# Convolving two channel tiles on TensorE instead of one in a Conformer and ConvFFN layer

## The diff under test

Tiles 4 and 6 are convolved on TensorE, with 21 taps each, and VectorE has six tiles with 117 taps; ScalarE's products are 89 instead of 94. The places of gatings, shift and squares in the order of ScalarE and VectorE are changed, and so is the order of tiles in the statistics, which now ends with tile 6. The diagonal matrices are two loads, of 1,344 KB each. The 9 fillers in the statistics are gone, and the warm-up ahead of the first projection has 9 fillers instead of 16; the 13 after the statistics stay. The first eight w_down tiles are loaded as the w_out slots come free, no longer in turn with w_up tiles. The integers from which the fillers' operand is made lie in the diag buffer.

```diff
-PE_TILE, PE_TAPS = 6, 23
+PE_TILES, PE_TAPS = (4, 6), 21
...
-    FIRST_TAPS = (18, 19, 18, 19, 18, 19, PE_TAPS, 20)
+    FIRST_TAPS = (19, 20, 19, 20, PE_TAPS, 19, PE_TAPS, 20)
...
-    PRODUCTS_BEFORE = (0, 6, 19, 31, 44, 56, 69, 77)
-    SQUARES_AFTER = (83, 89)
-    GLU_AT = {0: {16: 1}, 1: {15: 2}, 2: {13: 3}, 3: {11: 4}, 4: {8: 5}, 5: {6: 6}}
+    PRODUCTS_BEFORE = (0, 6, 19, 30, 40, 50, 58, 65)
+    SQUARES_AFTER = (70, 80)
+    SQUARED_LATE = (5, 4, 7, 6)
+    PE_OUT_AFTER = 84
+    GLU_AT = {0: {16: 1}, 1: {15: 2}, 2: {9: 3, 18: 4}, 3: {13: 5}, 5: {4: 6, 15: 7}}
...
-    LOAD_COLS, LOADS, KEEP_WARM, KEEP_WARM_CONV, KEEP_WARM_IN = 512, 16, 13, 9, 4
+    LOAD_COLS, LOADS, KEEP_WARM, KEEP_WARM_IN = 512, 9, 13, 4
...
-    SHIFT_PRODUCT = 66
-    SHIFTED_LATE, SHIFT_AT = 5, (5, 11)
-    STATS = (0, 1, 2, 3, 4, 5, 6, 7)
+    SHIFT_PRODUCT = 52
+    SHIFTED_LATE, SHIFT_AT = 4, (5, 11)
+    STATS = (0, 1, 2, 3, 5, 4, 7, 6)
...
-            sp.dma_start(diag[:, :, :].rearrange("p j c -> p (j c)"), diag_in).then_inc(diag_loaded, 16)
+            sp.wait_ge(spread_ready, 1)
+            for n in range(len(PE_TILES)):
+                sp.dma_start(diag[:, n].rearrange("p j c -> p (j c)"), diag_in[n]).then_inc(diag_loaded[n], 16)
...
-            for p in range(NP):
-                if p < SMALL:
-                    sp.wait_ge(out_done, p + 1)
-                else:
-                    sp.wait_ge(wd_lo_ready, p - SMALL + 1)
+            for p in range(SMALL):
+                sp.wait_ge(out_done, p + 1)
                 load_small(KT + p, w_down[p])
+            for p in range(NP - SMALL):
                 if p + BIG < NP:
                     sp.wait_ge(up_v, p + 1)
                     load_big(KT + BIG + p, w_up[p + BIG])
+                sp.wait_ge(wd_lo_ready, p + 1)
+                load_small(KT + SMALL + p, w_down[p + SMALL])
...
             load_table(ACT.Sqrt)
-            for c in range(SHIFTED_LATE + 1, KT):
-                if c == PE_TILE:
-                    a.wait_ge(pe_conv, 1)
-                    s.activation(vT[:, c, :], ps[:, B_PECONV, 0:TC], ACT.Identity, bias=col("dw_b", c)).then_inc(pe_conv_out, 1)
+            for c in SQUARED_LATE[2:]:
+                if c in PE_TILES:
+                    pe_out(c)
                 square(c, c + 1)
...
                 for c in STATS:
                     start, stop = c == STATS[0], c == STATS[-1]
-                    if c == PE_TILE:
-                        keep_busy(KEEP_WARM_CONV)
...
-            pe.wait_ge(diag_loaded, 16)
-            pe.wait_ge(glu_ready, PE_TILE + 1)
-            for j in range(PE_TAPS):
-                mm(ps[:, B_PECONV, 0:TC], diag[:, j, :], uT[:, PE_TILE, j:j + TC], start=(j == 0), stop=False)
             pe.wait_ge(ident_ready, 1)
-            pe.wait_ge(part_shifted, 1)
-            mm(ps[:, B_PECONV, 0:TC], ident[:, :], pe_part[:, :], start=False, stop=True).then_inc(pe_conv, 1)
+            pe.wait_ge(glu_ready, PE_TILES[-1] + 1)
+            for n, c in enumerate(PE_TILES):
+                bank = ps[:, B_PECONV[n], 0:TC]
+                pe.wait_ge(diag_loaded[n], 16)
+                for j in range(PE_TAPS):
+                    mm(bank, diag[:, n, j, :], uT[:, c, j:j + TC], start=(j == 0), stop=False)
+                pe.wait_ge(part_shifted, n + 1)
+                mm(bank, ident[:, :], pe_part[:, n, :], start=False, stop=True).then_inc(pe_conv, 1)
             pe.wait_ge(shift_ready, 1)
             stats()
             keep_busy(KEEP_WARM)
```

More of the change, by code:

```diff
@@ L44, in conformer_ffn_core @@
     EARLY = at["dw"]
-    FIRST_TAPS = (18, 19, 18, 19, 18, 19, PE_TAPS, 20)
-    DVE_TILES = tuple(c for c in range(KT) if c != PE_TILE)
+    FIRST_TAPS = (19, 20, 19, 20, PE_TAPS, 19, PE_TAPS, 20)
+    DVE_TILES = tuple(c for c in range(KT) if c not in PE_TILES)
     POOL_SUMS = [0]
@@ L85, in conformer_ffn_core @@
     HALVES = (slice(0, KT // 2), slice(KT // 2, KT))
-    B_GATE, B_A, B_STAT, B_PECONV = 0, 2, 7, 0
+    B_GATE, B_A, B_STAT, B_PECONV = 0, 2, 7, (0, 2)
     B_IDLE = 5
@@ L118, in conformer_ffn_core @@
         pool_sum = sb("pool_sum", [P, 2, TC])
-        pe_part = sb("pe_part", [P, TC])
+        pe_part = sb("pe_part", [P, len(PE_TILES), TC])
         neg_shift = sb("neg_shift", [P, TC])
@@ L125, in conformer_ffn_core @@
         ident = sb("ident", [P, P])
-        counts = sb("counts", [P, LOAD_COLS], mybir.dt.int32)
         spread = sb("spread", [P, LOAD_COLS], F32R)
@@ L130, in conformer_ffn_core @@
         unread = sb("unread", [P, 1])
-        diag = sb("diag", [P, PE_TAPS, P])
+        diag = sb("diag", [P, len(PE_TILES), PE_TAPS, P])
+        counts = diag[:, 0, 0:LOAD_COLS // P, :].rearrange("p j c -> p (j c)").bitcast(mybir.dt.int32)
         big = sb("big", [P, BIG, 2, KT, P])
@@ L159, in conformer_ffn_core @@
         ones_ready, ident_zero, ident_ready = sem("ones_ready"), sem("ident_zero"), sem("ident_ready")
-        diag_loaded = sem("diag_loaded")
+        diag_loaded = [sem(f"diag_loaded{n}") for n in range(len(PE_TILES))]
         counts_ready, spread_ready = sem("counts_ready"), sem("spread_ready")
@@ L193, in conv_slot @@
             return ps[:, B_CONV[n % 2], e * 256:e * 256 + TC]
-        shifted_ready, squared = {PE_TILE: (pe_conv_out, 1)}, {}
+        shifted_ready = {c: (pe_conv_out, n + 1) for n, c in enumerate(PE_TILES)}
         for n, c in enumerate(DVE_TILES):
             shifted_ready[c] = (shifted, 1) if c < SHIFTED_LATE else (dve_conv, n + 1)
-        for c in range(KT):
-            squared[c] = max(c - SHIFTED_LATE + 2, 1)
+        squared = {c: 1 for c in range(SHIFTED_LATE)}
+        for n, c in enumerate(SQUARED_LATE):
+            squared[c] = n + 2
         def up_tile(p, half):
@@ L244, in _ @@
             g = nc.gpsimd
-            g.iota(counts[:, :], pattern=[[7919, LOAD_COLS]], base=-4194304, channel_multiplier=40503).then_inc(counts_ready, 1)
+            g.iota(counts, pattern=[[7919, LOAD_COLS]], base=-4194304, channel_multiplier=40503).then_inc(counts_ready, 1)
             g.memset(ones[:, :], 1.0 / D).then_inc(ones_ready, 1)
@@ L266, in _ @@
                     else:
[L267 to L270, removed]
+                        if c in PE_TILES:
+                            dst = pe_part[:, PE_TILES.index(c), :]
+                        else:
+                            n = DVE_TILES.index(c)
+                            if n >= 2:
+                                pool.wait_ge(dve_conv, n - 1)
+                            dst = pool_sum[:, n % 2, :]
                         ins = g.tensor_tensor(dst, pool_acc[:, 0, :], pool_acc[:, 1, :], ALU.add)
@@ L273, in _ @@
                 number += count
-                if c == PE_TILE:
+                if c in PE_TILES:
                     pool.wait_ge(shift_ready, 1)
                     pool.wait_ge(pool_tap, POOL_SUMS[c + 1])
-                    g.tensor_tensor(pe_part[:, :], pe_part[:, :], neg_shift[:, :], ALU.add).then_inc(part_shifted, 1)
+                    part = pe_part[:, PE_TILES.index(c), :]
+                    g.tensor_tensor(part, part, neg_shift[:, :], ALU.add).then_inc(part_shifted, 1)
             pool.wait_ge(h2_ready, KT)
@@ L347, in square, with pe_out @@
                 s.activation(sq[:, first:end, 0:TC], vT[:, first:end, :], ACT.Square).then_inc(v_squared, 1)
+            def pe_out(c):
+                n = PE_TILES.index(c)
+                a.wait_ge(pe_conv, n + 1)
+                s.activation(vT[:, c, :], ps[:, B_PECONV[n], 0:TC], ACT.Identity,
+                             bias=col("dw_b", c)).then_inc(pe_conv_out, 1)
             a.wait_ge(taps_loaded, 16)
@@ L359, in _ @@
                     if number == SQUARES_AFTER[1]:
-                        square(SHIFTED_LATE, SHIFTED_LATE + 1)
+                        square(SQUARED_LATE[0], SQUARED_LATE[0] + 1)
+                    if number == PE_OUT_AFTER:
+                        pe_out(SQUARED_LATE[1])
+                        square(SQUARED_LATE[1], SQUARED_LATE[1] + 1)
             load_table(ACT.Sqrt)
-            for c in range(SHIFTED_LATE + 1, KT):
-                if c == PE_TILE:
-                    a.wait_ge(pe_conv, 1)
-                    s.activation(vT[:, c, :], ps[:, B_PECONV, 0:TC], ACT.Identity, bias=col("dw_b", c)).then_inc(pe_conv_out, 1)
+            for c in SQUARED_LATE[2:]:
+                if c in PE_TILES:
+                    pe_out(c)
                 square(c, c + 1)
@@ L420, in _ @@
             dve.wait_ge(counts_ready, 1)
-            v.tensor_scalar(spread[:, :], counts[:, :], 0.6180339, None, ALU.mult).then_inc(spread_ready, 1)
+            v.tensor_scalar(spread[:, :], counts, 0.6180339, None, ALU.mult).then_inc(spread_ready, 1)
             def square(tiles):
@@ L782 @@
     dw = np.asarray(cm_dw)[0].reshape(taps, kt, P).transpose(2, 1, 0)
-    diag = np.zeros((P, PE_TAPS, P), np.float32)
-    diag[np.arange(P), :, np.arange(P)] = dw[:, PE_TILE, :PE_TAPS]
```

(5 more changed lines are left out.)

## The program it belongs to

```python
def conformer_conv_module(h, w_in, b_in, dw, dw_b, ln_g, ln_b, w_out, b_out):
    u = h @ w_in + b_in
    a, g = jnp.split(u, 2, axis=-1)
    u = a * jax.nn.sigmoid(g)
    u = causal_dwconv(u, dw, dw_b)                 # 31 taps, each channel by itself
    u = jax.nn.silu(layernorm(u, ln_g, ln_b))
    return u @ w_out + b_out

def conv_ffn(h, w_up, dw, dw_b, w_down):
    u = causal_dwconv(h @ w_up, dw, dw_b)          # 3 taps
    g, v = jnp.split(u, 2, axis=-1)
    return (jax.nn.silu(g) * v) @ w_down

def reference(x, ...):                             # one layer, D = 1024, D_FF = 2816, SEQ = 1024
    h = rmsnorm(x, norm_mix)
    x = x + conformer_conv_module(h, ...)
    return x + conv_ffn(rmsnorm(x, norm_ffn), ...)
```

## The kernel as it stood

| | before |
|---|---|
| median of 3 runs | 195.04 us (194.46 to 195.08) |
| profiled execution | 194.37 us, span 192.3 us (slowest core) |
| TensorE, VectorE, ScalarE, GpSimd busy | 185.4, 114.7, 109.0, 89.7 us |
| chain that ended last | TensorE 95%, VectorE 2%, ScalarE 1% |
| taps on VectorE, products on ScalarE | 131 taps of 7 tiles, 94 products |
| diag load | 1,472 KB |
| granted TensorE clock, mean of each core | 0.999 to 1.000 |
| HBM read | 49.60 MB |

### One profiled run, no edit

The page is one execution under the profiler, slowest core; times in us unless marked ns, Lnnn a source line. Parts: engine busy times, 40 slices in busy tenths (PEclk is TensorE's granted clock), DMA queues, the critical chain, the costliest instruction groups (busy, mean ns, idle before and its releaser), DMA issues.

```text
span 192.3 us, 3914 instructions; the slowest of 8 cores (191.0 to 192.3 us)
## 1 busy us (share of the span) xinstructions
PE 185.4 (96%) x1382; PEld 176.4 (92%) x1382; DVE 114.7 (60%) x347; ACT 109.0 (57%) x273; POOL 89.7 (47%) x119
## 2 busy tenths in 40 slices
PE   5999999999999999999979999999999999999993
PEld 4899999999998999999969999999999999999981
DVE  2359999999996543780444444444544436556641
ACT  3555888888796952353145464544444445665451
POOL 3003988999780000040344444444444436466640
PEclk9999999999999999999999999999999999999999
DMA  4999999999999997079999999999999999100002
GB/s 129 259 327 336 351 324 356 308 351 347 325 341 341 339 313 247 7 213 267 290 344 336 308 327 327 327 296 317 331 324 316 322 331 337 49 0 0 3 0 109
DMA packets 9955, 50.37 MB, mean 262 GB/s; under 512 B 1232, under 2 KB 1360, under 8 KB 6096
## 3 DMA queue, kind: packets, MB, share of 16 engines
q1 hardware_dynamic: 9360, 49.31, 78.4%
q10 hardware_dynamic: 576, 0.82, 1.6%
HBM read 49.60 MB, written 0.52 MB: 261 GB/s over the span
## 4 chain that ended last, share of the span: by engine, by line
PE 95%; DVE 2%; ACT 1%; issue 0%; POOL 0%; POOLq 0%; DVEq 0%
PE ps L734 40%; PE ps L644 18%; PE ps L746 16%; PE ps L688 8%; PE ps L605 7%; PE ps L678 3%; PE ps L609 1%; PE ps L668 1%; PE ps L666 1%; PE ps L624 1%; DVE act L590 0%; PE ps L653 0%; ACT out_sb L412 0%; DVE spread L421 0%; POOL counts L245 0%
## 5 line engine op out<-in xcount | busy, mean ns | idle before, releaser
L283 POOL TENSOR_TENSOR wd_lo<-small,wd_hi 128x1024 fp32r<-128x1024 f32 x22 | 52.1, 2367 | 77.2 <-ACT wd_hi L390 52.6
L734 PEld LDWEIGHTS ps<-hT,big 128*128 128x128 f32 x672 | 78.0, 191 | 1.5
L734 PE MATMUL ps<-hT,big 128*128 128x130 f32 x672 | 78.2, 275 | 0.0
L390 ACT ACTIVATE wd_hi<-small 128x1024 fp32r<-128x1024 f32 x22 | 23.2, 1053 | 17.8 <-DMA small<-in_w_down 17.7
L337 ACT ACTIVATE prods<-uT,cols 128x130 f32<-128x130 f32 x94 | 29.5, 389 | 5.9 <-DVE uT L452 5.9
L644 PE MATMUL ps<-hT,big 128*128 128x160 f32 x224 | 32.1, 299 | 0.0
L581 DVE SCALAR_TENSOR_TENSOR y_g<-ps,cols,y_g 128x128 f32<-128x128 f32 x21 | 7.4, 351 | 40.4 <-ACT y_g L402 40.4
L644 PEld LDWEIGHTS ps<-hT,big 128*128 128x128 f32 x224 | 31.0, 190 | 0.1
L512 DVE SCALAR_TENSOR_TENSOR ps<-uT,cols,ps 128x130 f32<-128x130 f32 x110 | 30.2, 344 | 0.0
L265 POOL TENSOR_TENSOR pool_acc<-pool_acc,prods 128x130 f32<-128x130 f32 x62 | 25.0, 437 | 1.4 <-ACT prods L337 1.3
L409 ACT ACTIVATE act_hi<-act 128x128 fp32r<-128x128 f32 x22 | 6.8, 310 | 25.1 <-DVE act L590 25.1
(11 more groups left out here) (98 smaller groups left out, 195.3 us busy)
## 6 DMA issues: line engine op xcount, KB each, us to landing
big<-in_w_up SPq DMA_DIRECT2D x22, 1024.0 KB, 9.6
small<-in_w_down SPq DMA_DIRECT2D x22, 512.0 KB, 10.2
big<-in_w_in SPq DMA_DIRECT2D x7, 1024.0 KB, 20.3
small<-in_w_out SPq DMA_DIRECT2D x8, 512.0 KB, 30.6
diag<-in_diag SPq DMA_DIRECT2D x1, 1472.0 KB, 31.5
xT<-in_x SPq DMA_DIRECT2D x2, 320.0 KB, 4.7
big<-in_gate ACTq DMA_DIRECT2D x2, 256.0 KB, 7.8
big<-in_value SPq DMA_DIRECT2D x1, 512.0 KB, 8.7
```

The source lines that it names most:

```text
L283: g.tensor_tensor(wd_lo[:, p % WD, :], small[:, p % SMALL, :], wd_hi[:, p % WD, :].bitcast(F32), ALU.subtract).then_inc(wd_lo_ready, 1)
L390: s.activation(wd_hi[:, p % WD, :], small[:, p % SMALL, :], ACT.Copy).then_inc(wd_hi_ready, 1)
L734: ins = mm(ps[:, (2 * p + half) % UP_BANKS, 0:TC], big[:, p % BIG, half, k, :], h2, start=(k == 0), stop=(k == KT - 1))
```

## On the chip

The kernel now needs 1.7% more time.

The changed kernel took 197.96 us, the median of 4 runs (196.68 to 198.08), against 194.75 us (194.15 to 195.08) beside it: a ratio of 1.017, 95% interval 1.0144 to 1.0196, so 3.2 us slower. The profiled execution took 198.08 us, and its slowest core, core 3, has a span of 195.8 us. All ratios and times in this document leave out runs in which the clock of a whole die was disturbed. The slowest core's span was 195.7 to 196.0 us in three of the four runs, and 194.4 in the one that took 196.68.

What follows compares the result with a forecast made beforehand. TensorE was taken to bound the kernel almost everywhere. 195.04 us + 2.4 (second tile) - 1.6 (w_down loads) + 0.6 (start) = 196.4 us, range 194.5 to 197.9 us.

Steps and rivals of the forecast that it cites:

- only what changes TensorE's instruction stream, or a gap in it, counts: Whole kernel: waits are TensorE for 95% of the span, so VectorE's 14 fewer taps and one tile fewer buy nothing.
- The second tile's convolution: Between input projection and statistics: 40 more TensorE records, +4.47 us, less nine filler matmuls, 2.09 us; net +2.4 us.
- The new order of the w_down loads: Feed-forward stage: loading eight tiles while transfers idle removes ScalarE's wait in one 6.61 us round; 1.6 us off.
- The start: Ahead of the first tile: nine warm-ups leave TensorE idle some 2.5 us; +0.6 us on the slowest core.
- Cores on which the clock had not risen by then: First tile: on these cores part of it runs at the lower clock level, within the start's 0.6 us.
- ceiling of 1.7 us: Start of the kernel: the most the slowest core was thought able to lose, from a possible 0 to 1.7 us.

## Review

### Why the prediction missed

**Main cause of the outcome.** The warm-up was cut from sixteen matmuls to nine. They ended near 6 us, the projection of the changed kernel began at 7.3 to 8.4, and on some cores TensorE's clock stayed at the lower of its levels (1.2 instead of 2.4 GHz) through the gap, or fell back to it in the gap or soon behind it. On the slowest core the first tile's matmuls took twice their time, and everything behind it began 2.9 us later. With sixteen put back, the changed kernel went from 1.7% slower than the one before to 0.25% slower, 2.8 of the 3.2 us by these ratios and 1.9 by the plain times (197.96 against 196.09 us); with nine in the kernel before, nothing else changed, it became 1.9 us slower. The measured 197.96 us lies 0.06 us above the top of the predicted range, 197.9.

**That only what changes TensorE's instruction stream, or a gap in it, counts: right.** The chain of waits of the slowest core is TensorE from 2.04 us to 192.6 us but for that gap and 0.8 us ahead of the feed-forward part. VectorE's busy time fell from 114.7 to 105.3 us and bought nothing.

**The second tile's convolution, +2.4 us for 40 more matmul records on TensorE less nine fillers: right.** The stretch from the first diagonal matmul to the feed-forward part grew from 29.55 to 31.93 us. With this part of the change alone (sixteen warm-ups and the old order of the w_down loads) the kernel took 2.8 us more, interval 2.2 to 3.4; on the slowest core, whose chain then ran through a w_down load, the feed-forward part was 4.45 us longer than with the new load order, where it was 1.75 us longer before.

**The new order of the w_down loads, -1.6 us: right in mechanism, slightly small.** From the first up projection to the last matmuls the slowest core took 1.75 us less; alone in the kernel before the order gave 2.1 us (193.64 us, a ratio of 0.9893). The term was read from one core, while the wait differs from core to core.

**The start, +0.6 us, 0 to 1.7 possible: this is the step that failed.** The prediction had nine warm-ups end near 5.9 us, a gap of some 2.5 us and part of the first tile at the lower level on some cores. The gap came (2.12 us on the slowest core) and so did the slow matmuls; the size of the loss was wrong. On the slowest core it measured 2.9 us, over whole kernels 1.9 to 2.8 us. Three things were wrong in it.

- The 0.6 us was put on the slowest core, but it is less than any core with a slow first tile lost (1.0 us or more), so it fits only if most executions have no such core. In the two profiled executions with nine early warm-ups, 7 of 16 cores had a slow first tile (3 and 4 of 8). If cores were independent, an execution would have no such core with a chance of (9/16)^8, an estimate of about 1%. The loss was not the same on all: the two worst began the diagonal matmuls 2.9 and 3.0 us late, the other five at 49.81 to 50.78 us, 1.0 to 2.0 late, and one of the four runs of the changed kernel took only 196.68 us. What must be priced is the worst core of each execution: the five cores of the changed kernel with a quick first tile began them at 48.14 to 48.75 us, up to 0.7 earlier than the slowest core did before, and the kernel's time shows nothing of it.
- "Cores on which the clock had not risen by then" was too narrow. On one core it rose within the nine warm-ups, which took 3.80 us instead of 4.21, and fell again: behind 1.87 us without work the first records were quick, and from 9 to 12 us the granted clock was 0.50 and the statistics' matmuls took nearly twice their time.
- The prediction gives no working for its ceiling of 1.7 us; it had the lower level for part of the first tile. On the worst core it held to about 14 us, so 20 records that took 1.09 + 0.54 + 1.09 = 2.72 us before took 2.47 + 1.07 + 2.13 = 5.67, and the next 24 took 3.50 instead of 3.26. That is 3.2 us, less the 0.26 us by which the tile began earlier: 2.9. The length was there to be read in the kernel before, where the 22 matmuls of the tile took 6 us in all: wholly at half speed they would lose another 6, so 3.2 was within reach.

The forecast of 196.4 us is short by 1.6. With 2.9 instead of 0.6 in its sum it would have been 198.7, with the 1.9 us that nine warm-ups cost the kernel before, 197.7; 197.96 was measured.

The Trainium skill, page "TensorE: Matmul & The Clock Gate", section "What's actually happening", says that the moment of the rise varies from run to run, since the gate's measuring isn't aligned with the kernel's start. The traces agree that it varies: sixteen warm-ups took 5.27 to 6.72 us over 32 cores; they don't show why. The same section puts the penalty of the ramp under 1% of a typical kernel's span and advises against fitting a count of slow matmuls. Here seven fillers fewer cost 1.0% in the kernel before and 0.95 to 1.45% in the changed one, because the slow matmuls were no longer fillers but the first link of the chain; the measurement decides.

### What to carry to other kernels

Fillers ahead of the first real matmul have to last until its data are there on the core that gets them last; fillers that "wait for nothing" aren't waste when what follows is the chain's first link. In a program timed by its slowest core, read the start of every core before pricing a risk that strikes cores at random: some loss on 7 of 16 cores is some loss in nearly every execution. And when a change bundles three parts, here +2.8 (the second tile), -2.1 (the load order) and +1.9 us (the start), measure each alone: the load order by itself was a gain of 1.1%. The three add up to 2.6 us where 3.2 was measured, so they are sizes and not exact shares.

### What the runs showed of the hardware

A clock that has risen within the fillers can be lost behind an idle time of 1.87 us (core 2 of the changed kernel, nine fillers in 3.80 us). It fell not in the pause but 0.9 us after work had begun again: the granted clock is 1.00 up to 8.6 us and 0.50 from 8.8. On core 6 of the same execution it was kept: nine fillers in 3.68 us, 1.80 us idle, first 8 records in 1.32. It can also rise during a pause of 1.64 us (core 5). On all 32 cores of the four profiled kernels with sixteen warm-ups the first 8 records took 1.25 to 1.33 us, although some had idled 0.2 to 1.2 us ahead of them.

The granted clock of the windows doesn't show every slow start. For core 2 of the changed kernel it does:

```profile
8.40:12.00 3.60, 3.60 (x16) 3.60 (x15) 0.00 (x0) 0.43 (x2) 0.00 (x0) 0.53 1.05 348
```

For core 3, the worst, it reads 1.00 in the same window, with 14 records in it where the cores at full speed without a pause have 29:

```profile
8.40:12.00 3.60, 3.60 (x14) 3.60 (x15) 0.60 (x2) 1.10 (x4) 0.00 (x0) 1.00 1.05 335
```

The other core with the full loss, core 7 of the kernel before with nine warm-ups, reads 1.00 there too, with 13 records. That the clock was low on these two is read from their durations alone, twice those of a quick core; the granted clock shows it on the other five slow cores. So at the start of a trace the level is read from the matmuls' durations, and a mean clock of 0.999, as core 3 has, is no sign that nothing was slow.
